# A hybrid decoder layer on eight cores: the convolution as 32 by 32 block products, with an order for it, and loads laid out by partition

## The chip, the cores and the metric

The program runs on one Trainium2 chip, on all 8 cores; each core computes one of the 8 sequences of the batch, without talking to the others. A core has TensorE for matrix products, VectorE, ScalarE and GpSimd for the rest, and DMA queues that are fed by GpSimd and by SyncE (SP). The metric is the device time of the slowest core, in microseconds, as a median of several executions. All cores run the same instructions.

## The reference

A layer of 1024 channels on 2048 tokens per core. One projection of x feeds three groups of heads: an mLSTM with a causal convolution of 4 taps per channel, a block-sparse attention with rotary, and an attention on 256 memory tokens. Their gated outputs go through one output projection and a layer norm. Cut to what the change touches:

```python
proj = x @ w_in
x_m, z_m, q_a, k_a, v_a, z_a, q_c, z_c = _split_cols(proj, IN_SPLITS)
x_conv = jax.nn.silu(_causal_conv(x_m, mlstm_conv_w, mlstm_conv_b))
q_m = _blockdiag(x_conv, mlstm_wq)
k_m = _blockdiag(x_conv, mlstm_wk)
v_m = _blockdiag(x_m, mlstm_wv)
gates = jnp.concatenate([q_m, k_m, v_m], axis=-1) @ mlstm_w_gates + mlstm_b_gates
...
def _causal_conv(x, w, b):
    ...
    for j in range(k_w):
        out = out + xp[:, j:j + s] * w[j]
    return out
```

Each channel of the convolution depends on that channel alone.

## The kernel before

The tokens of a core are cut into 4 tiles of 512 (j), the 1024 channels of x_m into 8 chunks of 128 (c). x arrives transposed, channels on partitions. A projection tile (`project`, lines 670 to 676) is 8 matmuls of 128 x 128 weights on 512 columns, accumulated in one of the eight PSUM banks; ScalarE or VectorE evacuates it as bfloat16. For x_m the destination is `XM`, 512 columns with 3 more ahead, which `carry` (the event `halo`) copies from the tile before.

The convolution (`conv`, line 687) uses TensorE too: `DIAG` holds for each chunk and tap a 128 x 128 matrix with the tap's weights on its diagonal, built by VectorE at the start (line 1391), and four matmuls with shifted views of `XM` accumulate one chunk. ScalarE applies SiLU with the bias (line 969) into `XC`. So there are 4 x 8 x 4 = 128 such matmuls. The gates of the mLSTM (`gate`, lines 698 and 699) are 64 matmuls per tile of tokens, 8 columns each, on all of `XC` and `XM`; VectorE and ScalarE make logarithms of them, TensorE sums them up (`cumulate`, lines 708 and 709), and only then can the chunks of 128 tokens run: `unit` (U, block-diagonal products and turns), `m_scores` (S), `m_num` (num), `m_delta` (D).

Everything is in one list, `make_plan`. Each engine goes through it in order and does its part of each event. In four segments, one per tile of tokens, `weave` mixes the mLSTM chunk events of tile j (`main`) with projections, convolutions and gates of later tiles (`fills[j]`), in proportion to costs in microseconds written beside the events (MM = 0.2147 for a wide matmul). After the four segments come the attention items, the output projection (line 881) and the norm. Banks are assigned along the list: an event takes the bank that has been free longest, and TensorE waits, when it starts, until the last user of that bank has given it back.

Weights come in groups of 512 output columns into three slots, x in 512 tokens into two; both are asked for by GpSimd (line 1451), with a cast from float32 to bfloat16 on the way, at events `ldw` and `ldx`, as soon as TensorE has finished the last product that reads the slot. In DRAM a group of `w_in` is 1024 rows with a pitch of 5120 floats, so that each partition reads eight pieces of 512 floats; `xT`, `w_kv` and `memT` are read in the same manner. `castwo` casts w_out to bfloat16 in DRAM in eight parts, and SP loads it (`ldwo`) into `WO` after the segments. SP also spills and loads the mLSTM outputs (`catm_s`) and the rotary angles (`trig_s`). The k and q projections are rotated: VectorE makes two products (lines 1146 to 1148) into `RT1` and `RT2`, GpSimd adds them (line 1491), and the next one waits until it has.

## Time and profile before

| | |
|---|---|
| median of 3 runs | 670.33 us (669.57 to 670.59) |
| the profiled execution | 669.63 us |
| its span on the slowest core (6) | 668.1 us |
| spans of the 8 cores | 662.0 to 668.1 us |
| TensorE busy | 620.4 us (93%) |
| VectorE, ScalarE, GpSimd busy | 419.2, 349.7, 162.0 us |

The span runs from the first to the last instruction of a core. All rows below are of core 6, in microseconds from the start of its span. In the profile PE is TensorE, PEld its weight loads, DVE VectorE, ACT ScalarE, POOL GpSimd, SP SyncE. "Idle before" is the time in which an engine had no work ahead of an instruction, with the instruction or transfer that ended it. PEclk is the granted clock of TensorE, where 1.00 is 2.4 GHz and 0.50 is 1.2 GHz.

### The profile page before, as it was taken

How to read it: one execution, taken by the hardware profiler on the slowest of the kernel's cores; microseconds unless marked ns; L12 is line 12 of the kernel's file. 1: busy time of each engine (PE TensorE's matmuls, PEld its weight loads, DVE VectorE, ACT ScalarE, POOL GpSimd, SP SyncE). 2: the span in 40 equal slices, each digit the busy share in tenths (PEclk: the TensorE clock that was granted, in tenths of full speed). 3: DMA queues.
4: the chain of work that ended last, by engine and by line, in shares of the span. 5: the costliest groups of instructions: out<-in, count | busy, mean ns of one | idle time of the engine just before them, and what ended most of it. 6: DMA issues, size and time to landing. Idle time of an engine off the chain costs nothing.

```text
span 668.1 us, 14026 instructions; the slowest of 8 cores (662.0 to 668.1 us)
## 1 busy us (share of the span) xinstructions
PE 620.4 (93%) x4336; PEld 347.9 (52%) x4416; DVE 419.2 (63%) x972; ACT 349.7 (52%) x670; POOL 162.0 (24%) x201
## 2 busy tenths in 40 slices
PE   3999999899899999997897998999999999999995
PEld 2455556455555565653443554554455555555542
DVE  5216557897668667986467668867443647343576
ACT  0466448375769775632256754441666455566400
POOL 8002123474125323773127110024000000000000
PEclk9999999999999999997899999999999999999998
DMA  9955639369987477689934999325401223111322
GB/s 111 169 83 66 109 36 139 40 76 177 120 139 102 127 94 98 85 140 186 187 43 112 268 231 179 124 92 95 64 1 64 98 94 127 65 64 65 127 95 95
DMA packets 44328, 73.25 MB, mean 110 GB/s; under 512 B 2528, under 2 KB 34400, under 8 KB 42720
## 3 DMA queue, kind: packets, MB, share of 16 engines
q0 software_dynamic: 34464, 36.18, 41.5%
q1 hardware_dynamic: 9792, 36.16, 16.2%
q8 instruction: 39, 0.64, 0.4%
q14 instruction: 33, 0.27, 0.1%
HBM read 93.83 MB, written 18.87 MB: 169 GB/s over the span
## 4 chain that ended last, share of the span: by engine, by line
PE 76%; DVE 6%; DMA 6%; issue 5%; ACT 4%; POOL 1%; DVEq 0%; ACTq 0%; POOLq 0%
PE ps L676 25%; PE ps L881 15%; PE ps L670 8%; PE ps L834 5%; DMA arena<-xT 4%; PE ps L687 4%; PE ps L798 4%; PE ps L800 3%; DMA arena<-w_in 2%; PE ps L764 2%; PE ps L752 1%; DVE arena L1326 1%; PE ps L846 1%; PE ps L730 1%; PE ps L742 1%
## 5 line engine op out<-in xcount | busy, mean ns | idle before, releaser
L676 PE MATMUL ps<-arena 128*128 128x512 bf16 x863 | 228.5, 384 | 7.8 <-DMA arena<-w_in 3.2
L1051 ACT ACTIVATE arena<-ps 128x512 bf16<-128x512 f32 (+1 forms) x176 | 100.9, 578 | 90.1 <-PE ps L800 36.5
L881 PE MATMUL ps<-arena 128*128 128x512 bf16 x493 | 122.3, 379 | 0.9 <-issue 0.2
L676 PEld LDWEIGHTS ps<-arena 128*128 128x128 bf16 x896 | 82.6, 99 | 63.3 <-issue 10.7
L670 PE MATMUL ps<-arena 128*128 128x512 bf16 x368 | 99.9, 379 | 4.9 <-DMA arena<-w_in 2.9
L881 PEld LDWEIGHTS ps<-arena 128*128 128x128 bf16 x512 | 47.9, 98 | 47.0 <-issue 0.2
L1491 POOL TENSOR_TENSOR arena<-arena 128x512 bf16<-128x512 f32 x32 | 40.6, 1267 | 125.3 <-DVE arena L1148 125.2
L834 PEld LDWEIGHTS ps<-arena 128*128 128x128 bf16 x672 | 51.0, 98 | 34.5 <-issue 1.8
L1249 DVE SCALAR_TENSOR_TENSOR arena<-arena,ps 128x257 f32<-128x257 f32 x120 | 52.5, 480 | 24.4 <-PE ps L752 23.7
L834 PE MATMUL ps<-arena 128*128 128x129 bf16 x672 | 66.6, 220 | 0.9 <-ACT arena L1051 0.8
L1497 POOL CAST arena<-arena 128x514 bf16<-128x514 f32 x60 | 37.3, 624 | 80.5 <-PE ps L764 72.1
L1007 ACT CAST arena<-ps 128x512 bf16<-128x512 f32 x64 | 37.0, 588 | 32.4 <-PE ps L730 23.3
L1355 DVE SCALAR_TENSOR_TENSOR arena<-arena,ps 128x512 f32<-128x512 f32 x32 | 21.9, 685 | 48.4 <-PE ps L881 47.6
L961 ACT CAST arena<-ps 128x512 bf16<-128x512 f32 (+1 forms) x60 | 34.5, 579 | 30.7 <-PE ps L676 24.1
L670 PEld LDWEIGHTS ps<-arena 128*128 128x128 bf16 x384 | 33.9, 97 | 28.9 <-issue 4.6
L798 PE MATMUL ps<-arena 128*128 128x512 bf16 (+1 forms) x121 | 45.0, 372 | 2.7 <-DVE arena L1326 2.7
L1168 DVE SCALAR_TENSOR_TENSOR arena<-arena,ps 128x512 bf16<-128x512 f32 x32 | 21.8, 687 | 37.1 <-ACT arena L940 37.1
L1023 ACT COPY arena<-ps 128x257 f32<-128x257 f32 x64 | 23.8, 371 | 38.4 <-PE ps L764 33.2
L1504 POOL TENSOR_TENSOR arena<-arena 128x512 bf16<-128x512 f32 x32 | 37.1, 1180 | 18.7 <-DVE arena L1297 18.6
L1451 POOL DMA_DIRECT2D arena<-w_in x22 | 19.4, 880 | 79.3 <-PE ps L676 51.7
L1326 DVE SCALAR_TENSOR_TENSOR arena<-ps,arena 128x128 bf16<-128x128 f32 x128 | 36.0, 344 | 1.2
L1239 DVE SCALAR_TENSOR_TENSOR arena<-ps,arena,triT 128x128 bf16<-128x128 f32 x64 | 22.2, 347 | 20.2 <-PE ps L742 20.0
(153 smaller groups left out, 927.3 us busy)
## 6 DMA issues: line engine op xcount, KB each, us to landing
arena<-w_in POOLq DMA_DIRECT2D x18, 1024.0 KB, 13.0
arena<-x SPq DMA_DIRECT2D x16, 512.0 KB, 4.0
arena<-xT POOLq DMA_DIRECT2D x7, 1024.0 KB, 24.9
y<-arena SPq DMA_DIRECT2D x14, 512.0 KB, 2.7
wob_s<-w_out POOLq DMA_DIRECT2D x8, 512.0 KB, 10.4
catm_s<-arena SPq DMA_DIRECT2D x4, 1024.0 KB, 12.3
arena<-wob_s SPq DMA_DIRECT2D x4, 1024.0 KB, 11.4
arena<-catm_s SPq DMA_DIRECT2D x4, 1024.0 KB, 7.1
```

Source lines behind the costliest of these rows:

```text
L670: mm = pe.matmul(ps[b][:], X[j % 2][:, kc, sl128[c]], WR[sl][:, kc, :], start=kc == 0, stop=kc == 7)
L676: mm = pe.matmul(ps[b][:], WR[sl][:, kc, cs], X[xslot(kind, j)[1]][:, kc, :], start=kc == 0, stop=kc == 7)
L798: mm = pe.matmul(ps[b][:, lo:512], KA[:, h, sl128[kc]], qa[:, h, lo:512], start=True, stop=not (selw or own))
L834: mm = pe.matmul(ps[b][:, o:o + 129], E[:, idx % 4, lo + k * P:lo + (k + 1) * P], v, start=quarter % 2 == 0 and (idx, kc) == first, stop=q ...
L881: mm = pe.matmul(ps[b][:], src, WO[:, kc, half * 512:(half + 1) * 512], start=kc == 0, stop=kc == 11)
L1007: act.copy(dst, src).then_inc(*bank.freed(("U", i, u)))
L1051: act.activation(out=E[:, idx % 4, lo:hi], in_=ps[BANK["s", idx]][:, lo:hi], func=AF.Exp, scale=SC128).then_inc(*bank.freed(("s", idx)))
L1249: dve.scalar_tensor_tensor(C32[:, h, dc, 0:257], C32[:, h, dc, 0:257], WX[i // 4 % 2][:, 48 + n:49 + n], ps[BANK["D", i, h, dc]][:, 0:257] ...
L1326: stt = dve.scalar_tensor_tensor(ON[:, g % 2, sl128[quarter]], views[b][:, quarter % 2, 0:128], RD[:, g % 2, quarter:quarter + 1], Z[T][:, ...
L1491: pool.tensor_tensor(dst, RT1, RT2, ALU.add).then_inc(*rot.inc(*key))
L1497: pool.tensor_copy(CBF[:, h, :, 0:257], C32[:, h, :, 0:257]).then_inc(*cbf.inc(i, h))
L1504: pool.tensor_tensor(CATM[j % 2][:, c, :], TG[:, ec, :], CATM[j % 2][:, c, :], ALU.mult).then_inc(*outm.inc(j, h, ec))
```

## The change

The convolution is made of 32 x 32 blocks. `DIAG` keeps only the diagonal of each 32 x 32 block, 128 x 32 per chunk and tap, built by three VectorE operations. A group is four chunks (half the channels): for each tap, chunk k and strip r of 32 partitions one matmul reads strip r of chunk 4g + k and writes partitions 32k to 32k + 31 of the bank of output chunk 4g + r. That is 64 matmuls per group, eight groups in all, and it turns strips and chunks around. The channels of x_m are therefore stored turned beforehand (`_turned`: columns of w_in, the taps, w_v, the v part of the gate weights), and come out of the convolution in their own order; the v unit writes its result with the strips put back.

Before, each chunk had an event `conv`, done by TensorE and ScalarE. Now one event `conv` per group is TensorE's, waits for all four x_m tiles of the group and for four banks, and ScalarE has an event `silu` per chunk. `make_plan` has a function `conv(g, j, beside)` that puts each `silu` and two quarters of other tiles after it in turn. The fills are written anew for it; the four k tiles of token tile 2 go from the fourth segment to the third, ahead of its convolution.

The inputs `xT`, `w_in`, `w_kv`, `memT` and `w_out` are laid out by partition on the host, so that a load reads one contiguous run per partition (16 KB of float32 for a group of weights or a tile of x, 8 KB for the half loads at the start). `wob_s` has two dimensions. `asked` puts the load of x of token tile 3 ahead of the weight load beside it. The load with n = 6, x of the third tile of tokens for the query pass, waits in addition until the last part of w_out is in `WO`.

```diff
-    def xs(j, cs, convs=()):
...
+    def conv(g, j, beside):
+
+        return [(8 * MM, ("conv", g, j))] + [x for k in range(4) for x in [(0, ("silu", 4 * g + k, j))] + beside[2 * k:2 * k + 2]] + beside[8:]
...
-    first += quarters(range(4, 8), (0, 1)) + [(0, ("gw",))] + convs(range(4))
-    first += quarters(range(4, 8), (2, 3)) + convs(range(4, 8))
-    first += [(0, ("pos0",)), (0, ("halo", 1))]
-    first += tile("xm", 0, 1)
...
+    first += quarters(range(4, 8), (0, 1)) + [(0, ("gw",))] + conv(0, 0, quarters(range(4, 8), (2, 3)))
+    first += conv(1, 0, []) + [(0, ("pos0",)), (0, ("halo", 1))]
+    plan += [e for _, e in first + gates(0, [xs(1, (0, 1)), xs(1, (2, 3, 4))])]
...
-        + [(0, ("halo", 3))] + gates(2, [tile("xm", c, 3) for c in range(4)]),
...
+        + [(0, ("halo", 3))] + xs(3, (0,)) + conv(1, 2, xs(3, (1,))) + gates(2, [xs(3, (2,)) + xs(3, (3,))[0:2], xs(3, (3,))[2:], xs(3, (4,))]),
...
-    xT_d = din("xT", [DM, NT])
+    xT_d = din("xT", [4, P, 8 * 512])
...
-    w_in_d = din("w_in", [DM, INW])
+    w_in_d = din("w_in", [INW // 512, P, 8 * 512])
...
+                def conv(g, j):
+                    w.wait_ge(*dw[g])
                     w.wait_ge(*(halo[j] if j else pads["xm"]))
-                    w.wait_ge(*bank.is_free(("xm", c, j)))
-                    acquire(b, ("conv", c, j))
+                    for c in range(4 * g, 4 * g + 4):
+                        w.wait_ge(*bank.is_free(("xm", c, j)))
+                    for r in range(4):
+                        acquire(BANK["conv", 4 * g + r, j], ("conv", 4 * g + r, j))
                     for tap in range(4):
-                        mm = pe.matmul(ps[b][:], DIAG[:, c, tap, :], XM[j % 2][:, c, tap:tap + 512], start=tap == 0, stop=tap == 3)
-                    mm.then_inc(*bank.filled(("conv", c, j)))
+                        for k in range(4):
+                            for r in range(4):
+                                rows, cols, c = sl32[r], sl32[k], 4 * g + k
+                                mm = pe.matmul(ps[BANK["conv", 4 * g + r, j]][cols, :], DIAG[rows, c, tap, :], XM[j % 2][rows, c, tap:tap + 512], start=tap == 0, stop=tap == 3)
+                                if tap == 3 and k == 3:
+                                    mm.then_inc(*bank.filled(("conv", 4 * g + r, j)))
...
+                        if n == 6:
+                            w.wait_ge(*d_wo[3]["w"])
+                    load(d_x[n % 2], (n,), flat(X[n % 2]), xT_d[n % 4])
```

TensorE, the first tile of tokens, with the semaphores that it waits for (`dw` the diagonals, `free` a bank given back, `d_w` and `d_x` loads). Before, from the first convolution on:

```order
L687 MATMUL ps<-arena 128x512 [waits dw,pads,free2]
L687 MATMUL ps<-arena 128x512 x3
L687 MATMUL ps<-arena 128x512 [waits dw,free3]
...
L687 MATMUL ps<-arena 128x512 [waits dw,free5]
L687 MATMUL ps<-arena 128x512 x3
L676 MATMUL ps<-arena 128x512 [waits d_w011]
L676 MATMUL ps<-arena 128x512 x15
L687 MATMUL ps<-arena 128x512 [waits dw,free6,free2]
```

Now:

```order
L689 MATMUL ps<-arena 32x512 [waits dw,pads,free2,free3,free4,free5]
L689 MATMUL ps<-arena 32x512 x63
L674 MATMUL ps<-arena 128x512 [waits d_w011]
L674 MATMUL ps<-arena 128x512 x15
L689 MATMUL ps<-arena 32x512 [waits dw,free6,free7,free0,free1,free2,free3]
L689 MATMUL ps<-arena 32x512 x63
L701 MATMUL ps<-arena 128x8 [waits gw,free4,free5,free2,free6,free3,free7]
```

The waits of four convolutions stand together ahead of the first, and the gates (L701) follow the second group directly.

ScalarE at the same place, copies of x_m (L961, now L964) and SiLU (L969, now L972), up to the logarithms of the gates (L985, now L988). Before:

```order
L961 CAST arena<-ps 128x512 x3
L969 ACTIVATE arena<-ps,convb_s 128x512 x4
L961 CAST arena<-ps 128x512 x3
L969 ACTIVATE arena<-ps,convb_s 128x512 x4
L961 CAST arena<-ps 128x512
L985 ACTIVATE arena<-arena 128x16
```

Now:

```order
L964 CAST arena<-ps 128x512 x3
L972 ACTIVATE arena<-ps,convb_s 128x512
L964 CAST arena<-ps 128x512
L972 ACTIVATE arena<-ps,convb_s 128x512
L964 CAST arena<-ps 128x512
L972 ACTIVATE arena<-ps,convb_s 128x512
L964 CAST arena<-ps 128x512
L972 ACTIVATE arena<-ps,convb_s 128x512 x5
L988 ACTIVATE arena<-arena 128x16
```

Copies and SiLU alternate now, and the copy of the next x_m tile no longer stands ahead of the gates.

VectorE at the k tiles of token tile 2 (three operations each, L1146 to L1148, now L1149 to L1151). Before, in the fourth segment, a v tile stands between two k tiles on TensorE, and on VectorE a piece reads:

```order
L1146 TENSOR_TENSOR arena<-ps,arena 128x512
L1147 TENSOR_TENSOR arena<-ps,arena 64x512
L1148 TENSOR_TENSOR arena<-ps,arena 64x512
L1254 BN_STATS arena<-arena 128x6
L1256 BN_AGGR arena<-arena 128x2
L1249 SCALAR_TENSOR_TENSOR arena<-arena,ps 128x257 x2
L1268 SCALAR_TENSOR_TENSOR arena<-arena 128x8 x2
L1270 TENSOR_TENSOR arena<-arena 128x16
L1272 TENSOR_TENSOR arena<-arena 128x16
L1275 SCALAR_TENSOR_TENSOR arena<-arena 128x16
L1239 SCALAR_TENSOR_TENSOR arena<-ps,arena,triT 128x128
L1146 TENSOR_TENSOR arena<-ps,arena 128x512
```

Now, in the third:

```order
L1149 TENSOR_TENSOR arena<-ps,arena 128x512
L1150 TENSOR_TENSOR arena<-ps,arena 64x512
L1151 TENSOR_TENSOR arena<-ps,arena 64x512
L1242 SCALAR_TENSOR_TENSOR arena<-ps,arena,triT 128x128
L1149 TENSOR_TENSOR arena<-ps,arena 128x512
L1150 TENSOR_TENSOR arena<-ps,arena 64x512
L1151 TENSOR_TENSOR arena<-ps,arena 64x512
L1257 BN_STATS arena<-arena 128x6
L1259 BN_AGGR arena<-arena 128x2
L1252 SCALAR_TENSOR_TENSOR arena<-arena,ps 128x257 x2
L1230 TENSOR_TENSOR arena<-ps,arena 128x512 x2
L1149 TENSOR_TENSOR arena<-ps,arena 128x512
```

The k tiles have moved ahead and closer together.

## Rows read from the trace of the kernel before

**Rows 1.** The page: the span, and each engine's busy us (share) and instructions.

```profile
span 668.1 us, 14026 instructions; the slowest of 8 cores (662.0 to 668.1 us)
...
PE 620.4 (93%) x4336; PEld 347.9 (52%) x4416; DVE 419.2 (63%) x972; ACT 349.7 (52%) x670; POOL 162.0 (24%) x201
```

**Rows 2.** The page, the chain that ended last, by engine.

```profile
PE 76%; DVE 6%; DMA 6%; issue 5%; ACT 4%; POOL 1%; DVEq 0%; ACTq 0%; POOLq 0%
```

**Rows 3.** Waits of TensorE: us in total, times, longest.

```profile
PE ps L674 <- DMA arena<-w_kv: 4.4, 1, 4.4
PE ps L676 <- DMA arena<-w_in: 3.2, 1, 3.2
PE ps L708 <- ACT arena L987: 3.1, 3, 1.1
...
PE ps L676 <- DMA arena<-xT: 2.8, 1, 2.8
```

**Rows 4.** Timeline: start, us, instruction, count, [idle before <- what ended it].

```profile
14.34 13.00 PE L676 MATMUL ps<-arena 128*128 128x512 bf16 x47 [3.20 <-DMA arena<-w_in]
...
290.34 0.94 POOL L1451 DMA_DIRECT2D arena<-w_kv  x1
...
307.03 1.86 PE L674 MATMUL ps<-arena 128*128 128x512 bf16 x4 [4.35 <-DMA arena<-w_kv]
...
326.00 0.59 PE L676 MATMUL ps<-arena 128*128 128x512 bf16 x2 [2.78 <-DMA arena<-xT]
...
342.47 0.92 POOL L1451 DMA_DIRECT2D arena<-w_in  x1 [0.83 <-PE ps L676]
...
355.32 1.89 PE L670 MATMUL ps<-arena 128*128 128x512 bf16 x8 [2.73 <-DMA arena<-w_in]
```

**Rows 5.** Windows: stretch, length, PE, PEld, DVE, ACT, POOL busy, PEclk, DMA, GB/s.

```profile
241.00:300.00 59.00, 56.45 (x392) 33.37 (x398) 48.32 (x107) 34.51 (x68) 32.74 (x36) 1.00 0.80 112
...
307.00:313.00 6.00, 5.97 (x17) 2.53 (x18) 3.98 (x10) 0.96 (x2) 2.72 (x4) 0.50 1.05 124
...
326.00:330.00 4.00, 4.00 (x17) 1.98 (x18) 1.26 (x3) 0.00 (x0) 0.00 (x0) 0.57 1.15 170
```

**Rows 6.** The chain in order of time: start, us, what.

```profile
2.50 11.60 DMA arena<-w_in
...
27.34 3.46 PE ps L687 x16
...
296.25 29.51 DMA arena<-xT
```

**Rows 7.** Timeline of TensorE, gate matmuls, the first and last of 47 rows.

```profile
39.45 0.17 PE L698 MATMUL ps<-arena 128*128 128x8 bf16 x1
...
40.60 0.17 PE L698 MATMUL ps<-arena 128*128 128x8 bf16 x1
```

**Rows 8.** Line 698, weight loads: ns min/median/max, first and last start.

```profile
L698 PEld LDWEIGHTS ps<-arena x128: 94/95/99, 39.1 to 239.4; 128*128 128x128 bf16 x128
```

**Rows 9.** TensorE's groups: busy us, mean ns of one, idle before.

```profile
L687 PE MATMUL ps<-arena 128*128 128x512 bf16 x124 | 31.3, 379 | 0.2
```

**Rows 10.** ScalarE's groups, x_m copies and SiLU, in the same form.

```profile
L961 ACT CAST arena<-ps 128x512 bf16<-128x512 f32 x58 | 33.8, 587 | 30.5 <-PE ps L676 24.1 <-PE ps L670 4.7 <-PE ps L674 1.6
...
L969 ACT ACTIVATE arena<-ps,convb_s 128x512 bf16<-128x512 f32 x32 | 21.6, 687 | 14.6 <-PE ps L687 12.1 <-DVE arena L1297 1.2 <-remote 1.1
```

**Rows 11.** Timeline of TensorE, the running sums of token tile 0.

```profile
43.79 0.37 PE L708 MATMUL ps<-arena,U 128*128 128x16 f32 x2 [1.00 <-ACT arena L987]
```

**Rows 12.** Timeline of VectorE, first and last of four k tiles in succession.

```profile
277.10 0.69 DVE L1146 TENSOR_TENSOR arena<-ps,arena 128x512 f32<-128x512 f32 x1
...
288.34 0.69 DVE L1146 TENSOR_TENSOR arena<-ps,arena 128x512 f32<-128x512 f32 x1
```

**Rows 13.** DMA queues (q0 GpSimd's, q1 SP's): packets, MB, share of 16 engines.

```profile
q0 software_dynamic: 34464, 36.18, 41.5%
q1 hardware_dynamic: 9792, 36.16, 16.2%
```

More of the change, by code:

```diff
@@ L174, in queries, with asked @@
         return [e for c, cc in zip(cs, ccs) for e in tile("q", c, j) + tile("qc", cc, j)]
+    def asked(ev, n):
+        k = max(k for k, e in enumerate(ev) if e[1][0] == "ldw")
+        return ev[:k] + [(0, ("ldx", n))] + ev[k:]
     def with_angles(ev, js):
@@ new lines, in make_plan @@
+    first += conv(1, 0, []) + [(0, ("pos0",)), (0, ("halo", 1))]
+    plan += [e for _, e in first + gates(0, [xs(1, (0, 1)), xs(1, (2, 3, 4))])]
+    fills = [
+        with_angles(conv(0, 1, xs(1, range(5, 8))) + tile("zm", 0, 0) + conv(1, 1, tiles("zm", 0)[4:]), (0,)) + [(0, ("halo", 2))] + with_angles(tiles("zm", 1), (1,)) + gates(1, [kv(0, (c,)) for c in (0, 1)]),
+        kv(0, (2, 3)) + [(0, ("ldx", 2))] + asked(kv(1, range(4)), 3) + with_angles(xs(2, range(5)) + conv(0, 2, xs(2, range(5, 8))), (2,))
+        + [(0, ("halo", 3))] + xs(3, (0,)) + conv(1, 2, xs(3, (1,))) + gates(2, [xs(3, (2,)) + xs(3, (3,))[0:2], xs(3, (3,))[2:], xs(3, (4,))]),
+        xs(3, range(5, 8)) + with_angles(tiles("zm", 2), (3,)) + tiles("k", 2) + conv(0, 3, tile("zm", 0, 3) + tile("zm", 1, 3)) + conv(1, 3, half_tiles("zm", 0, 3)[8:])
+        + gates(3, [tile("zm", 4, 3) + tile("zm", 5, 3)[0:2], tile("zm", 5, 3)[2:], tile("zm", 6, 3), tile("zm", 7, 3)]),
+        [(0, ("ldm",))] + tiles("v", 2) + [(0, ("ldx", 4))] + tiles("km", 0) + tile("k", 0, 3) + tile("k", 1, 3) + tile("v", 0, 3) + tile("k", 2, 3) + tile("k", 3, 3)
@@ L538, in build_nc @@
         sl128 = [slice(i * P, (i + 1) * P) for i in range(16)]
+        sl32 = [slice(32 * r, 32 * r + 32) for r in range(4)]
         TWO_PI = 2.0 * np.pi
@@ L615, in uses @@
                 return own if a[0] == HEADS[g][0] else [], own if a[0] == HEADS[g][-1] else []
-            if kind in ("ot", "conv", "cum", "U", "S", "num", "tr", "sg", "sT"):
+            if kind == "conv":
+                return [("conv", 4 * a[0] + k, a[1]) for k in range(4)], []
+            if kind == "silu":
+                return [], [("conv",) + a]
+            if kind in ("ot", "cum", "U", "S", "num", "tr", "sg", "sT"):
                 return [ev], [ev]
@@ L1448, in _, with flat @@
                 w = Waits(pool)
+                def flat(t):
+                    return t.rearrange("p a b -> p (a b)")
                 def load(s, label, dst, src):
@@ L1646, in _ @@
                             w.wait_ge(*d_cats[3])
-                        sp.dma_start(out=WO[:, k0:k0 + 4, :], in_=wob_d[:, k0:k0 + 4, :]).then_inc(*d_wo[part].inc("w"))
+                        sp.dma_start(out=WO[:, k0:k0 + 4, :].rearrange("p a b -> p (a b)"), in_=wob_d[:, 1024 * k0:1024 * k0 + 4096]).then_inc(*d_wo[part].inc("w"))
                     elif kind == "pos0":
@@ L1683, in build, with _turned, _grouped @@
     return build_nc(counts)
+def _turned(a, axis):
+    a = np.asarray(a, dtype=np.float32)
+    s = a.shape
+    return np.swapaxes(a.reshape(s[:axis] + (2, 4, 4, s[axis] // 32) + s[axis + 1:]), axis + 1, axis + 2).reshape(s)
+def _grouped(a, n):
+    a = np.asarray(a, dtype=np.float32)
+    kc = a.shape[0] // P
+    a = a.reshape(kc, P, a.shape[1] // n, n).transpose(2, 1, 0, 3)
+    return np.ascontiguousarray(a.reshape(a.shape[0], P, kc * n))
 def _prep_shared(inp):
```

85 lines of the change are left out of this document (36 added, 49 removed).

## The prediction, made before the changed kernel ran

> **What bounds the kernel now.** I read the page's busy times first: TensorE is busy 620.4 of 668.1 us, VectorE 419.2, ScalarE 349.7 [rows 1]. The reader is to see one engine with hardly a gap, and no second one near it. The chain of work that ended last says the same: 76% of it is TensorE, 6% is DMA [rows 2]. So two things can shorten the kernel: less work on TensorE, or fewer of its 48 us without work. Third, the table of waits shows who makes it wait in the middle of the program: weights and x that come late (4.4, 3.2 and 2.8 us) and, three times, the gate chain before the running sums (3.1 us together) [rows 3]. The timeline places the late loads: the first matmul on x starts at 14.34 after 3.20 us without work; w_kv is asked for at 290.34 and used at 307.03 after 4.35; x is waited for until 326.00 (2.78); w_in asked for at 342.47 is used at 355.32 after 2.73 [rows 4]. The windows show what such a wait costs behind it: from 307 to 313 the granted clock is 0.50, its lower level, from 326 to 330 it is 0.57 on average [rows 5]. The change works on both: 128 convolution matmuls, and the loads.
>
> **Part 1, the convolution.** The chain has 16 of its matmuls, each with a weight load, in 3.46 us [rows 6], 216 ns each. There are eight such groups (4 tiles of tokens, 2 halves): 27.7 us on TensorE. In their place come 8 times 64 matmuls of 32 rows by 32 columns, still 512 columns of x each. No row of before has one. The floor comes from the narrowest matmuls there are: of the gate matmuls, 47 rows of the timeline run from 39.45 to 40.60, 46 steps in 1.15 us, 25 ns per pair of load and matmul [rows 7], and their weight loads are 128 wide [rows 8]. That bounds issue, not streaming, since they move 8 columns. A tile's own four taps in turn need 4 x 216 = 0.86 us per group, less than 64 x 25 ns = 1.60 us, if all sixteen tiles of the array run beside each other. The ends are therefore 1.60 us per group (an issue floor) and 64 x 216 ns = 13.8 us (nothing beside anything). I take 1.60, the row that has the same pairs of instructions: 8 x (3.46 - 1.60) = **-14.9 us**.
>
> Going from whole-array to small-tile matmuls may cost the tail of the last one. A 512-column matmul lasts 379 ns [rows 9] and the next starts after 216, so 0.16 us, at 16 edges: 0 to 2.6 us. I take half, **+1.3**. The Trainium skill, TensorEngine Tiling (Array Packing), section Key Properties, says that a change of tiling mode drains TensorE; by it the term would be the whole 2.6, which no row of before can show.
>
> **Part 2, where the groups stand.** In the first tile of tokens the second group now needs all four x_m tiles and is followed by the gates at once; before, two quarters of a tile and a whole x_m tile of the next tokens stood between. ScalarE has four SiLU of 0.69 and three copies of 0.59 between the groups [rows 10], 4.5 us, while TensorE has 3.45 us of projections: a wait of some 0.9. Behind the second group the gates wait for four SiLU, 4 x 0.69 and a start, 2.9 us. Summed up: from the first group to the running sums it was 27.34 to 43.79 [rows 6, 11], 16.4 us, with 1.00 us of wait. It becomes 1.6 + 3.45 + 0.9 + 1.6 + 2.9 + 1.6 (64 gate matmuls of 25 ns) + 3.45 (two tiles, which now cover the 1.00) = 15.5. That is 0.9 less, where part 1 counted 3.7: **+2.8**. A wait of 2.9 us may bring the lower clock: the one of 2.78 did, the one of 2.73 did not [rows 4, 5]. The former had six 512-column matmuls at 427 ns in place of 216, 1.3 us; half of it is **+0.6**.
>
> Before the third gates (token tile 2) one x_m tile and a few small products, 2.9 us of TensorE, stand beside four SiLU and three copies of ScalarE, 4.4 us: +1.5. Before the running sums of tiles 2 and 3 stands half a tile more than before, 0.86 us each against waits of about 1: -1.7. Together **-0.2**.
>
> A group takes four of the eight PSUM banks at a time and gives them back one SiLU at a time, so the projections and chunk products beside it turn over in four banks. From 241 to 300 VectorE is busy 48.3 of 59 us [rows 5], and part 1 takes TensorE time out of just such stretches. I allow **+2** (0 to 8) for it. The k projections of tile 2 now stand four in a row. Each holds VectorE for three operations and then waits for GpSimd's rotation of the one ahead; where k tiles follow each other closely their starts are at 277.10 and 288.34 with two between, 3.75 us each [rows 12], and TensorE makes one in 1.72 plus the work woven in, some 2.5. Four times 1.2 us pile up in front of the next group: 5 us at most, of which four tiles' banks hide the greater part: **+2** (0 to 5). The diagonals shrink from eight VectorE operations to three, and all of them lie in the wait for the first load: nothing.
>
> **Part 3, the loads.** GpSimd's queue wrote 36.18 MB in 34464 packets at 41.5% of 16 engines: 0.415 x 16 x 668.1 / 34464 = 129 ns per packet of 1.05 KB, read as float32, so 16 bytes a ns. SP's queue: 177 ns per 3.69 KB, 21 bytes a ns [rows 13]. With one run of 8 or 16 KB per partition the packets can be as long as SP's, and the time per byte fall to 16/21 = 0.78, or not at all if memory is what holds them. There is a second effect: the long loads share their engines with SP's spills, and a packet of 1 KB against one of 3.7 KB gets the smaller part of an engine. The Trainium skill, DMA: Bandwidth & Descriptors, section Queues, rings and completion order, says that each engine goes round its queues packet by packet; by that rule alone the late loads would gain more than 0.78 gives.
>
> The first load took 11.60 us [rows 6]; at 0.78 of its 9 or so of transfer it lands some 2 us earlier, and I take **-1.6** (0 to -3). The w_kv load needs 16.7 us (290.34 to 307.03) and has 12.3 before it is missed: 0.78 gives 13.0. x needs 29.51 [rows 6] and had 27.0; at 0.78 it needs 23.0, but 4.35 us of wait and 2.5 us of slow clock in those 27.0 go as well, so 20.1 are left and up to 3 us of wait remain, or none by equal shares. The third, 12.8 us at 0.78, is 10.0 against 10.1. At stake are 4.35 + 2.78 + 2.73, and twelve wide matmuls of the 17 from 307 to 313 (12 x 0.211 = 2.5 us) and six after 326 (1.3) at the slow clock: 13.7. I take **-11.5**, with 0 and -13.7 as ends.
>
> The x of token tile 2 for the query pass is asked for after the last part of w_out has landed. On GpSimd's queue only three loads stand behind it, all for products of tiles that come a whole stage later: cost nothing; if that cover were gone it would show as a wait of TensorE for xT or w_in after 400 us, of up to the 12 us that such a load takes.
>
> **The sum.** -14.9 + 1.3 + 2.8 + 0.6 - 0.2 + 2 + 2 - 1.6 - 11.5 = -19.5 us. The rows are of a run of 669.63 us (span 668.1), 0.7 under the median of 670.33. From the median: 650.8, said as **651**.
>
> **The rivals.**
> - *The pipelines eat it.* Banks and VectorE take the upper ends (8 and 5 in place of 2 and 2): +9, 660. For it: 82% on VectorE. Against: of the long waits in the middle none is for VectorE [rows 3].
> - *The loads come no sooner*, since eight cores pull on memory at once: -1.6 and -11.5 fall away, 664. For it: a packet's mean of 129 ns may be memory's, not the packet's. Here the change does not do what its layout is for.
> - *One tile at a time in a strip of 32 rows.* If a weight load must wait for the running matmul of its own rows, each of four strips has 16 pairs of 216 + 25 ns in turn, 3.86 us per group in place of 1.60: +18, 669. The projections speak against it: they load 128 x 128 weights beside a running matmul on the same rows, at 216 ns for both. The Trainium skill, TensorE: Matmul & The Clock Gate, section Packing small matmuls, states that loads overlap only with matmuls of other row groups; by that rule the result would be this one.
> - *Slower: the small matmuls stream one after another.* 13.8 us per group in place of 1.60, +98: 749. It decides from a pair of 25 + 19.5/0.512 = 63 ns upward: there all that the change wins is gone. For it: no row shows two matmuls side by side. Against: nothing but the four-fold and sixteen-fold independence of operands and banks.
>
> **How the numbers follow.** Forecast 0.60, pipelines 0.15, loads 0.12, strips 0.06, one after another 0.04, and 0.03 for a stall that I don't see. The forecast's own range is 642 (drains, waits and piles at nothing, all loads in time) to 658. With the next two cases, 642 to 665; that leaves out 0.13 and the tails. Two tenths of a per cent is about what can be told from no change (669.0 to 671.7). Faster: 0.60 + 0.15 + 0.12 and half of strips, 0.90. Same 0.03, slower 0.07.
>
> **What would show it.** Right: each group of 64 small matmuls spans about 1.6 us from its first start to the next work; the waits for w_kv, xT and w_in in the middle are under 2 us in all, and no stretch from 300 to 330 has a clock of 0.5; a wait of about 3 us for ScalarE before the first gates; GpSimd's queue has far fewer and longer packets and a smaller share. Wrong: a group of 3 us or more; packets still of 1 KB; new waits of TensorE for VectorE beside the k tiles of tile 2, or for a bank beside a group.

## The result, and the profile after

The changed kernel took 681.79 us (680.27 to 682.45), the kernel before 670.13 (669.57 to 670.59) beside it: a ratio of 1.0169 (95% interval 1.0151 to 1.0188). Forecast were 651 and a range of 642 to 665. It is 11.7 us slower, where 19 us less were expected. In the runs below a few executions show a lower granted clock on one or both halves of the chip and take some per cent longer; ratios leave these out and medians in microseconds do not, so the two need not divide out.

The page of the changed kernel, slowest core 4, answers to [rows 1, 2, 13]:

```profile
span 679.7 us, 14867 instructions; the slowest of 8 cores (667.5 to 679.7 us)
...
PE 615.4 (91%) x4800; PEld 343.1 (50%) x4800; DVE 415.3 (61%) x967; ACT 348.6 (51%) x670; POOL 149.9 (22%) x201
...
q0 software_dynamic: 6048, 36.18, 32.1%
q1 hardware_dynamic: 9792, 36.16, 15.6%
...
PE 72%; DVE 9%; DMA 8%; issue 5%; ACT 3%; POOL 1%; DVEq 0%; ACTq 0%; POOLq 0%; SPq 0%
```

TensorE is busy 5 us less, but the span is 11.6 longer: its time without work rose from 48 to 64 us, and the chain goes over VectorE and DMA more than before. GpSimd's queue has a sixth of the packets and 32.1% in place of 41.5%.

Its waits of TensorE answer to [rows 3]: us in total, times, longest.

```profile
PE ps L720 <- DVE arena L1385: 7.0, 1, 7.0
PE ps L689 <- DVE arena L1157: 6.2, 1, 6.2
PE ps L701 <- ACT arena L972: 5.9, 2, 3.2
PE ps L674 <- DMA arena<-w_in: 5.0, 3, 2.9
PE ps L670 <- DMA arena<-memT: 4.9, 1, 4.9
PE ps L674 <- DVE arena L1151: 4.7, 1, 4.7
PE ps L689 <- DVE arena L1252: 4.1, 1, 4.1
```

The first wait is the start's, 7.4 us in the kernel before. The waits for w_kv and xT are gone. Of the 5.0 for w_in 2.85 are the start's too (3.20 before), so in the middle 9.9 us of waits for loads became 2.2 for w_in and 4.9 for memT. In their place stand others: the second convolution group waits for a copy by VectorE (L1157), the gates (L701) twice for four SiLU (L972), a group (L689) for VectorE behind the k tiles, and k_m for memT. These stand at places where the order was changed. The 4.7 us for the rotation (L1151) have a load behind them, as the chain below shows.

The timeline of the first token tile, TensorE, then of VectorE (start, us, instruction, [idle before <- what ended it]) shows both the good and the bad:

```profile
13.56 5.08 PE L674 MATMUL ps<-arena 128*128 128x512 bf16 x16 [2.85 <-DMA arena<-w_in]
...
26.82 0.38 PE L674 MATMUL ps<-arena 128*128 128x512 bf16 x1
27.12 1.14 PE L689 MATMUL ps<-arena 32*32 32x512 bf16 x64
28.19 3.63 PE L674 MATMUL ps<-arena 128*128 128x512 bf16 x16
...
34.01 1.10 DVE L1186 TENSOR_TENSOR arena<-arena 128x256 f32<-128x256 f32 x3 [9.47 <-DMA arena<-wg]
...
36.84 0.68 DVE L1157 CAST arena<-ps 128x512 bf16<-128x512 f32 x1
...
37.97 1.94 PE L689 MATMUL ps<-arena 32*32 32x512 bf16 x64 [6.15 <-DVE arena L1157]
...
42.61 0.17 PE L701 MATMUL ps<-arena 128*128 128x8 bf16 x1 [2.71 <-ACT arena L972]
...
44.32 5.05 PE L674 MATMUL ps<-arena 128*128 128x512 bf16 x16
...
49.21 0.29 PE L711 MATMUL ps<-arena,U 128*128 128x16 f32 x2
```

64 block products take 1.07 us from the first start to that of the next projection, against 3.46 for the 16 wide ones [rows 6]. But the second group comes 6.15 us late. VectorE does the last x_m copy behind the preparation of the gate weights, for which it stood 9.47 us waiting for `wg`. Behind the wait the group lasts 1.94 us and sixteen projections 5.05 in place of 3.63. The running sums start at 49.21; before it was 43.79 [rows 11].

Windows of the changed kernel (stretch, length, busy us of PE, PEld, DVE, ACT, POOL, then PEclk, DMA share, GB/s):

```profile
0.00:50.00 50.00, 29.84 (x294) 15.80 (x295) 11.21 (x22) 12.20 (x20) 13.63 (x40) 0.90 0.73 121
...
307.00:313.00 6.00, 5.72 (x40) 3.04 (x38) 0.88 (x2) 0.96 (x2) 1.85 (x4) 1.00 0.98 169
303.00:345.00 42.00, 34.56 (x207) 18.12 (x205) 26.64 (x56) 11.87 (x25) 17.32 (x21) 0.88 0.91 188
```

and of 303 to 345 in the kernel before:

```profile
303.00:345.00 42.00, 35.03 (x177) 17.67 (x181) 24.43 (x52) 15.23 (x29) 13.07 (x15) 0.88 0.80 132
```

The stretch 307 to 313, at 0.50 before [rows 5], has the full clock, yet 303 to 345 is at 0.88 with 7 us without work in both kernels: on these two cores, the slowest of each, another wait took the place of those for w_kv and x. The chain in order of time names the load behind it, `trig_s`, and two more ahead of this stretch (start, us, what):

```profile
19.95 13.96 DMA arena<-wg
267.23 12.61 DMA arena<-memT
302.57 12.34 DMA arena<-trig_s
```

Three loads of 12 to 14 us each lie on the chain: `wg` and the rotary table `trig_s` are SP's, and memT is GpSimd's but has lost the tiles that stood ahead of its use. The same load of `trig_s` landed after 3.4 us on core 6 of the kernel before. On the seven other cores of the changed kernel it took 4.8 to 6.6 us; the slowest core is the one where it took 12.3, though core 3, with 6.6, is only 0.8 us shorter. The issues by kind (KB, median us from issue to landing), after:

```profile
arena<-w_in POOLq DMA_DIRECT2D x18, 1024.0 KB, 10.6
...
arena<-xT POOLq DMA_DIRECT2D x7, 1024.0 KB, 14.2
...
arena<-wg SPq DMA_DIRECT2D x1, 384.0 KB, 14.0
```

and before:

```profile
arena<-w_in POOLq DMA_DIRECT2D x18, 1024.0 KB, 13.0
...
arena<-xT POOLq DMA_DIRECT2D x7, 1024.0 KB, 24.9
...
arena<-wg SPq DMA_DIRECT2D x1, 384.0 KB, 7.7
```

GpSimd's loads land earlier and SP's `wg` lands 6.3 us later. Not all of the first is the layout's: in e1 below, which has the new order and the old layout, w_in takes 11.5 us and xT 17.1, so the greater part of both drops came with the order and the hold. `wg` takes 7.9 us there, so its delay is the layout's.

### The profile page after: what moved, and what is told of

Read it like the earlier page. It is cut to its first block, busy times and chain, and to the rows that moved or that the text cites. A ratio compares the mean times of both kernels' runs of the same rounds, so it can differ in the third digit from the quotient of the medians.

```text
span 679.7 us, 14867 instructions; the slowest of 8 cores (667.5 to 679.7 us)
## 1 busy us (share of the span) xinstructions
PE 615.4 (91%) x4800; PEld 343.1 (50%) x4800; DVE 415.3 (61%) x967; ACT 348.6 (51%) x670; POOL 149.9 (22%) x201
## 3 DMA queue, kind: packets, MB, share of 16 engines
q0 software_dynamic: 6048, 36.18, 32.1%
q1 hardware_dynamic: 9792, 36.16, 15.6%
## 4 chain that ended last, share of the span: by engine, by line
PE 72%; DVE 9%; DMA 8%; issue 5%; ACT 3%; POOL 1%; DVEq 0%; ACTq 0%; POOLq 0%; SPq 0%
PE ps L674 23%; PE ps L884 15%; PE ps L668 7%; PE ps L837 5%; PE ps L801 4%; PE ps L803 2%; DMA arena<-w_in 2%; DMA arena<-wg 2%; DMA arena<-memT 2%; DMA arena<-trig_s 2%; PE ps L767 2%; PE ps L755 2%; DVE arena L1151 1%; DVE arena L1150 1%; PE ps L689 1%
## 5 line engine op out<-in xcount | busy, mean ns | idle before, releaser
L674 PE MATMUL ps<-arena 128*128 128x512 bf16 x896 | 238.6, 386 | 10.8 <-DMA arena<-w_in 5.0
L884 PE MATMUL ps<-arena 128*128 128x512 bf16 x512 | 125.4, 379 | 0.0
L674 PEld LDWEIGHTS ps<-arena 128*128 128x128 bf16 x896 | 81.9, 99 | 67.6 <-issue 18.4
L668 PE MATMUL ps<-arena 128*128 128x512 bf16 x384 | 104.9, 384 | 1.2 <-DVE arena L1242 1.0
L1252 DVE SCALAR_TENSOR_TENSOR arena<-arena,ps 128x257 f32<-128x257 f32 x120 | 52.5, 480 | 24.2 <-PE ps L755 22.1
L964 ACT CAST arena<-ps 128x512 bf16<-128x512 f32 (+1 forms) x60 | 34.7, 582 | 36.1 <-PE ps L674 26.8
L801 PE MATMUL ps<-arena 128*128 128x512 bf16 (+1 forms) x128 | 47.7, 372 | 2.6 <-DVE arena L1329 2.6
L1149 DVE TENSOR_TENSOR arena<-ps,arena 128x512 f32<-128x512 f32 x32 | 22.0, 688 | 22.6 <-PE ps L674 10.4
## 6 DMA issues: line engine op xcount, KB each, us to landing
arena<-w_in POOLq DMA_DIRECT2D x18, 1024.0 KB, 10.6
catm_s<-arena SPq DMA_DIRECT2D x4, 1024.0 KB, 11.5
```

The costliest lines, as they stand in the source:

```text
L668: mm = pe.matmul(ps[b][:], X[j % 2][:, kc, sl128[c]], WR[sl][:, kc, :], start=kc == 0, stop=kc == 7)
L674: mm = pe.matmul(ps[b][:], WR[sl][:, kc, cs], X[xslot(kind, j)[1]][:, kc, :], start=kc == 0, stop=kc == 7)
L801: mm = pe.matmul(ps[b][:, lo:512], KA[:, h, sl128[kc]], qa[:, h, lo:512], start=True, stop=not (selw or own))
L884: mm = pe.matmul(ps[b][:], src, WO[:, kc, half * 512:(half + 1) * 512], start=kc == 0, stop=kc == 11)
L1252: dve.scalar_tensor_tensor(C32[:, h, dc, 0:257], C32[:, h, dc, 0:257], WX[i // 4 % 2][:, 48 + n:49 + n], ps[BANK["D", i, h, dc]][:, 0:257] ...
```

## The experiments

Ratios are to the kernel before, on the same chip, with 95% intervals; 1% is 6.7 us. Runs with "again" in the name repeat one on another chip. The diffs show the main lines, cut to what differs.

### Which part costs: layout, products, order

**e1**: the changed kernel with DRAM layout and loads of the kernel before; the hold on x stays.

```diff
-    w_in_d = din("w_in", [INW // 512, P, 8 * 512])
+    w_in_d = din("w_in", [DM, INW])
...
-load(d_x[n % 2], (n,), flat(X[n % 2]), xT_d[n % 4])
+load(d_x[n % 2], (n,), X[n % 2][:], xT_v[:, :, 512 * (n % 4):512 * (n % 4) + 512])
```

> The changed kernel with its loads read as before (rows of 512 floats with a pitch), the block products and their order kept. Theory A (long packets of GpSimd's queue starve SP's loads): the trace after shows TensorE waiting 6.2 us behind the gate weights of the start (their 384 KB took 14.0 us against 7.7), 4.7 and 2.2 us behind the rotary table of the query pass (12.3 us to land), and slow clock behind each. With the old reads both loads land in their old times: these waits (13 us and some 5 us of slow clock) go, while 4 to 10 us of waits for x and w_kv come back: 668 to 675, faster than the 681.8 after by 1% or more, GpSimd's queue back at 34464 packets. Theory B (the loads are no worse, the new order is what costs): 682 or more, since only help is taken away.

Measured 682.25 us, ratio 1.0182 (1.0153 to 1.0211): the same as the changed kernel. Waits of TensorE on its slowest core:

```profile
PE ps L680 <- DMA arena<-w_in: 8.7, 3, 3.0
...
PE ps L676 <- DMA arena<-memT: 6.6, 1, 6.6
...
PE ps L680 <- DMA arena<-xT: 3.1, 1, 3.1
...
PE ps L695 <- DVE arena L1163: 1.2, 1, 1.2
```

Loads are late again (8.7, 6.6, 3.1), but the wait for the x_m copy fell from 6.2 to 1.2, since `wg` lands after 7.9 us. The wait of 4.7 us for the rotation is gone as well, since `trig_s` lands after 4.4 us (3.2 to 4.9 on the eight cores). On the slowest cores the new layout saves 8.5 us of waits for loads by GpSimd (18.4 in e1, 9.9 in the changed kernel) and adds 9.7 us behind loads by SP. In this order gain and loss of the layout cancel.

**e2**: the layout alone in the kernel before, without the hold on x (the reverse of e1's diff).

```diff
-    xT_d = din("xT", [DM, NT])
+    xT_d = din("xT", [4, P, 8 * 512])
```

> The kernel before with the new layout of its inputs alone. Theory A: the gate weights come some 6 us late here too, but only the last of the first eight convolutions stands behind them, so TensorE waits some 4 us there; the rotary table comes late for the first q tile, 3 to 5 us; against that the waits for w_kv, x and w_in of before (9.9 us and their slow clock) are mostly gone. 664 to 674, no clear change. Theory B: only the gain is left, 656 to 662.

Measured 676.44 us, 1.0102 (1.0054 to 1.0150), slower than before. Waits on the slowest core:

```profile
PE ps L875 <- DMA arena<-wob_s: 12.4, 1, 12.4
```

The output projection waits 12.4 us for w_out, which SP loads while GpSimd's x passes. SP's spill just ahead of it took 29.4 us here, and 15.7 at the same place in e17.

**e12 and e17**: e2 with the hold.

```diff
+                        if n == 6:
+                            w.wait_ge(*d_wo[3]["w"])
```

> The kernel before with the new layout and with the hold on x of the third token tile, the convolution and the order as before. Without the hold (e2) it took 676.44, with a wait of 12.4 us for w_out on the slowest core. Theory (the load of x takes the engines from SP's loads of w_out in that place, and the hold gives them back): the 12.4 us wait is gone, 664 to 670. Rival (the layout costs by slowing SP's other loads, gate weights and the rotary table, and w_out is one of many): 672 to 676.

> e12 once more (the kernel before with the new layout and the hold on x), on another chip. Its ratio was 0.9942 with a wide interval, which is that of the mended order with the block products (0.9941 and 0.9949). If the layout with its hold makes the whole gain of the mended kernel, this stays at 0.992 to 0.996, and block products and mended order together are worth nothing beyond it. If the block products carry part of it, this is 0.998 or more.

Measured 0.9942 (0.9909 to 0.9975) and 0.9944 (0.9923 to 0.9964; 666.76 us). The wait for w_out is gone, and layout with hold make the kernel 3.8 us faster with nothing else changed. Between e2 and e17 the hold makes 10.6 us. No run has the hold without the new layout in this order, so how the 3.8 divides is not shown.

**e8**: the changed kernel without the hold.

```diff
-                        if n == 6:
-                            w.wait_ge(*d_wo[3]["w"])
```

> The changed kernel without the wait that holds the x load of the query pass for token tile 2 until w_out is in. In the layout alone (e2) the slowest core waited 12.4 us for a part of w_out. Theory A in its smaller form (long packets of GpSimd's queue push SP's loads back where both are in flight): that wait comes here too, some cores longer by 5 to 12 us: 684 to 692. If the wait is without effect, 682.

Measured 689.13 us, 1.0274 (1.0254 to 1.0295), 7 us more. Its chain in order of time:

```profile
374.78 25.07 DMA catm_s<-arena
402.88 19.14 DMA arena<-ln_b
```

SP's spill takes 25 us and the load behind it 19, where the changed kernel has 13.7 and 10.3 at the same place, and TensorE waits 5.5 us for VectorE, which waits for that load.

**e3**: the changed kernel with 128 x 128 diagonals, 16 matmuls a group, in the changed order.

```diff
-                        for k in range(4):
-                            for r in range(4):
-                                rows, cols, c = sl32[r], sl32[k], 4 * g + k
-                                mm = pe.matmul(ps[BANK["conv", 4 * g + r, j]][cols, :], DIAG[rows, c, tap, :], XM[j % 2][rows, c, tap:tap + 512], ...)
+                        for c in range(4 * g, 4 * g + 4):
+                            mm = pe.matmul(ps[BANK["conv", c, j]][:], DIAG[:, c, tap, :], XM[j % 2][:, c, tap:tap + 512], ...)
```

> The changed kernel with its order, events and loads, but each convolution group made of 16 matmuls of 128 x 128 on diagonals as before (channels not turned). It measures what the block products give by themselves. A group of 64 block products spans 1.07 us to the next work in the trace after, one of 16 wide ones 3.46: 8 x 2.4 = 19 us more work for TensorE. If the block products' gain reaches the end in full, 701; if half of it was eaten by waits that they lengthen (four banks, four SiLU in a row, VectorE), 690. Under 685 would mean that the order's waits hide nearly all of the gain.

Measured 694.74 us, 1.0377 (1.0337 to 1.0416). So the block products give 2.08%, 13.9 us, and layout, hold and order together cost 25.3. Over e17, which differs in the order alone, that is 29 us.

### Which places of the order

**e4**: the k tiles of token tile 2 back in the fourth segment. **e5**: the gate weights prepared after the last copy. **e6**: other tiles ahead of the gates as cover, in tiles 0 and 2.

```diff
-with_angles(tiles("zm", 2), (3,)) + tiles("k", 2) + conv(0, 3,
+with_angles(tiles("zm", 2), (3,)) + conv(0, 3,
...
-[(0, ("ldm",))] + tiles("v", 2) + [(0, ("ldx", 4))]
+[(0, ("ldm",))] + kv(2, range(4)) + [(0, ("ldx", 4))]
```

```diff
-quarters(range(4, 8), (0, 1)) + [(0, ("gw",))] + conv(0, 0, quarters(range(4, 8), (2, 3)))
-first += conv(1, 0, [])
+quarters(range(4, 8), (0, 1)) + conv(0, 0, quarters(range(4, 8), (2, 3)))
+first += [(0, ("gw",))] + conv(1, 0, [])
```

```diff
-(0, ("halo", 1))]
-gates(0, [xs(1, (0, 1)), xs(1, (2, 3, 4))])
+(0, ("halo", 1))] + xs(1, (0, 1))
+gates(0, [xs(1, (2,)), xs(1, (3, 4))])
...
-xs(3, (0,)) + conv(1, 2, xs(3, (1,))) + gates(2, [xs(3, (2,)) + xs(3, (3,))[0:2], xs(3, (3,))[2:], xs(3, (4,))])
+xs(3, (0,)) + conv(1, 2, xs(3, (1, 2))) + gates(2, [xs(3, (3,)), xs(3, (4,)), xs(3, (5,))])
```

> The changed kernel with the four k tiles of token tile 2 back in the fourth segment, each with its v tile, everything else kept. Theory C (moving them took the cover from the memT load and piled up VectorE): the wait for memT (4.9 us on the slowest core, 3.0 on the fastest) and the waits for VectorE ahead of the first convolution group of tile 3 (4.1, then 0.5 and 0.6) go, with their slow clock: 670 to 675. If the k tiles cost nothing where they are, 682.

> The changed kernel with VectorE's step on the gate weights moved behind its copy of the last x_m tile of the first tokens; nothing else. Theory D (the order costs: in the changed kernel the second convolution group needs all four x_m copies, and VectorE does the last of them behind the gate weights, which it waits for until 34 us): the wait of 6.2 us ahead of the second group goes, the gates start near 37.5 in place of 42.8, and the 16 projections at the low clock behind them (427 ns in place of 216, 3.4 us) may be back at the high one: 673 to 677. If the start is not on the path to the end or the wait only moves to the gates, 681 or 682.

> The changed kernel with one more thing between the second convolution group and the gates: for tile 0 two x_m tiles of the next tokens ahead of the gates and one behind, for tile 2 one x_m tile more ahead of the gates. Theory D: TensorE's two waits for SiLU ahead of the gates (3.2 and 2.7 us) go, at the price of up to 1 us each ahead of the running sums; with less slow clock 674 to 678. If these waits are hidden by something later, 682.

Measured: e4 676.22 us, 1.0091 (1.0061 to 1.0122); e5 677.30, 1.0103 (1.0070 to 1.0136); e6 674.65, 1.0062 (1.0044 to 1.0079). Below the changed kernel's ratio that is 5.2, 4.4 and 7.2 us. In e4 no wait for memT is left, and none of 4.7 us behind the rotary table, but a new one:

```profile
PE ps L733 <- ACT arena L934: 5.7, 1, 5.7
```

**e7 and e14**: all three, the "mended order".

> The changed kernel with three mends together: the k tiles of token tile 2 back, the gate weights later, the cover ahead of the gates. If they add up (-5.6 as measured for the k tiles, -6, -5): 663 to 667, faster than the kernel before by up to 1%. If another wait takes their place (the loads of x, w_kv and w_in that TensorE then reaches sooner): 668 to 674.

> The mended order (e7) once more, beside e13 and e15. It had a ratio of 0.994 to the kernel before. Expected: 0.991 to 0.997, and 13 to 17 us below e13.

> The changed kernel once more, as the measure for the three beside it on the same chip. It took 681.79 us against 670.13, a ratio of 1.017. Expected: 1.014 to 1.020.

Measured: e7 666.59 us, 0.9941 (0.9920 to 0.9961); e14 667.25, 0.9949 (0.9931 to 0.9967), beside the changed kernel again at 682.6, 1.0161 (1.0123 to 1.0198). The mended kernel is 3.4 to 4.0 us faster than the kernel before, 0.5 to 0.6%, with both intervals clear of 1. The timeline of e14 at the place shown above reads:

```profile
27.82 1.14 PE L689 MATMUL ps<-arena 32*32 32x512 bf16 x64
29.11 3.40 PE L674 MATMUL ps<-arena 128*128 128x512 bf16 x15 [0.16 <-issue]
33.67 1.13 PE L689 MATMUL ps<-arena 32*32 32x512 bf16 x64 [1.16 <-DVE arena L1157]
34.96 3.40 PE L674 MATMUL ps<-arena 128*128 128x512 bf16 x15 [0.16 <-issue]
38.19 0.17 PE L701 MATMUL ps<-arena 128*128 128x8 bf16 x1
...
42.69 0.36 PE L711 MATMUL ps<-arena,U 128*128 128x16 f32 x2 [1.00 <-ACT arena L990]
```

1.16 us of wait in place of 6.15, none ahead of the gates, and running sums 6.5 us earlier than in the changed kernel. (One of 16 projection records is missing in two rows.)

**e11**: in e7, two of those k tiles moved forward again, one beside each group of token tile 3.

```diff
-conv(0, 3, tile("zm", 0, 3) + tile("zm", 1, 3)) + conv(1, 3, half_tiles("zm", 0, 3)[8:])
+conv(0, 3, tile("zm", 0, 3) + tile("k", 0, 2)) + conv(1, 3, tile("zm", 1, 3) + tile("k", 1, 2) + tile("zm", 2, 3) + tile("zm", 3, 3))
```

> The mended order (e7), but two of the k tiles of token tile 2 stand beside the two groups of token tile 3, one each, with z_m tiles between. Theory (what the moved k tiles cost was their pile on VectorE and the lost cover of memT and w_kv; two apart cost neither, and one z_m tile less waits for ScalarE beside each group): 664 to 667, no worse than e7. Rival (any k tile ahead of the fourth segment takes cover from memT, w_kv and x): 668 to 672, with a wait for memT or w_kv of 2 us or more.

Measured 679.15 us beside 672.50 for the kernel before, 1.0079 (1.0047 to 1.0111), 9 us worse than e7. Neither account fits: no wait for memT, w_kv or x is among the long ones, but on the slowest core

```profile
PE ps L737 <- DVE arena L1151: 9.0, 1, 9.0
```

TensorE's turns of the chunks (L737) wait 9 us for a rotated tile on VectorE. This is not at the two moved tiles but in the fourth segment, at 307 to 316 us, and behind it stands SP's rotary table again. VectorE's timeline and the chain:

```profile
313.79 0.69 DVE L1149 TENSOR_TENSOR arena<-ps,arena 128x512 f32<-128x512 f32 x1 [10.28 <-DMA arena<-trig_s]
```

```profile
298.58 14.98 DMA arena<-trig_s
```

On the eight cores this load took 7.7 to 15.6 us; the two with 15.0 and 15.6 are the two longest cores (677.1 and 674.5 us), and the two with 7.7 and 7.9 the two shortest (664.6 and 664.3). In e14 it took 4.1 to 7.8, and with the old layout (e15) 3.3 to 5.1. So the new place of the two tiles let the first tile that needs the table come before the table. No run has this order with the old layout, which would separate the two.

### What is the layout worth once the order is mended

**e9 and e15**: the mended order with e1's edit; the hold stays in both.

```diff
-    w_in_d = din("w_in", [INW // 512, P, 8 * 512])
+    w_in_d = din("w_in", [DM, INW])
```

> The mended order (e7) with the DRAM layout and the loads of the kernel before. Theory (layout nets to nothing in any order: GpSimd's long packets speed its own loads and push SP's back): 664 to 669 us, e7 measured 666.59. Rival (in the changed order the gain of the layout hid behind other waits, and the mended order sets it free): the waits for w_kv, x and w_in in the middle come back, 671 us or more, and up to 678 with the 11.5 us that the prediction gave to the loads.

> e9 once more (the mended order, loads as before), since e9 and e7 were measured on different chips: ratios 1.0073 and 0.9941, 9 us apart, against the 0 to 2 us that my theory gave. If the layout is worth nothing, this comes within 2 us of e14; if it is worth what the two ratios say once the order leaves TensorE no other waits, 7 to 11 us above e14.

Measured: e9 1.0073 (1.0034 to 1.0111); e15 1.0069 (1.0045 to 1.0092; 674.91 us) beside e14's 0.9949. Here the layout is worth 8 us. That refutes my expectation in e9 that it nets to nothing in any order. e15's waits:

```profile
PE ps L680 <- DMA arena<-w_in: 11.7, 5, 3.6
...
PE ps L680 <- DMA arena<-xT: 3.0, 2, 2.1
```

against 6.5 for w_in and none above 1.0 for xT in e14. In the mended order a `wg` of 13.6 us costs nothing, as the copy no longer stands behind it.

### What the products give, and in which order of strips

**e10 and e18**: the mended order with e3's edit.

```diff
-        DIAG = view(195632, [P, 8, 4, 32])
+        DIAG = view(195632, [P, 8, 4, P])
```

> The mended order (e7) with the 128 x 128 diagonals in place of the 32 x 32 blocks, 16 matmuls of 216 ns per group. Theory (a group costs 3.46 us in place of 1.07, and the mended order has no waits left that the longer groups would fill): 8 x 2.4 = 19 us more, 683 to 687. Rival (part of the 19 us lies beside ScalarE's SiLU and copies whatever the order is, as in the changed kernel, where the same edit cost 13): 677 to 681.

> e10 once more (the mended order with 128 x 128 diagonals), on the same chip as e17. Its ratio was 1.0282. The count of TensorE's time, 8 x 2.4 = 19 us, gives 1.023 over the mended kernel's 0.9945. Expected 1.022 to 1.030; under 1.015 would mean that e10 was disturbed. Over e17 it shows what the order that the block products need costs by itself.

Measured: e10 1.0282 (1.0226 to 1.0339), e18 1.0253 (1.0220 to 1.0286; 687.02 us). Over e14 the second is 3.04%, 20.4 us: the count of 8 x 2.4 = 19 is met. But over e17, which differs from it in order alone, it is 3.09%, 20.7 us. With wide products, even the mended order costs what the block products bring. A piece of it can be seen in the windows from 190 to 260, of e17, then e18, then e14:

```profile
190.00:260.00 70.00, 68.58 (x543) 41.05 (x541) 47.69 (x127) 50.03 (x98) 25.62 (x35) 1.00 0.61 109
```

```profile
190.00:260.00 70.00, 59.31 (x458) 33.88 (x464) 40.77 (x106) 39.42 (x80) 22.75 (x30) 0.93 0.45 83
```

```profile
190.00:260.00 70.00, 57.87 (x572) 34.59 (x579) 42.86 (x113) 46.09 (x91) 22.92 (x31) 0.95 0.38 79
```

In this stretch TensorE is without work for 1.4 us in e17, and for 10.7 and 12.1 in the mended order. ScalarE's timeline in e14:

```profile
226.08 0.60 ACT L934 ACTIVATE arena<-ps 128x512 bf16<-128x512 f32 x1 [6.37 <-DMA catm_s<-arena]
```

The z_m tiles beside the group of token tile 3 need a buffer that SP is still spilling, and ScalarE's SiLU and copies queue behind that one instruction. TensorE's longest wait there is 4.85 us in e14 and 6.88 in e18, both for this evacuation (L934, in e18 L931). With the old layout (e15) it is 3.65, so the layout is not what makes it. The rest of the 12.1 us are waits of under 2 us, and no run moved the z_m tiles.

**e16**: the mended kernel with the two inner loops exchanged.

```diff
-                        for k in range(4):
-                            for r in range(4):
+                        for r in range(4):
+                            for k in range(4):
```

> The mended order (e7) with the two inner loops of the block products exchanged: four matmuls in a row read the same strip of 32 partitions and write four strips of four different chunks' columns. If a weight load must wait for the running matmul of its own rows, a group costs up to 64 x 60 ns = 3.9 us, 8 x 2.8 = 22 us more than e14. If all sixteen tiles run beside each other whatever the order, the group stays at 1.1 us and the time within 1 us of e14. A strip that can keep only one matmul at a time while the others idle would give 64 x 216 ns = 13.8 us a group, 100 us more.

Measured 666.80 us, 0.9941 (0.9918 to 0.9964), as e14. Its timeline:

```profile
27.81 1.14 PE L689 MATMUL ps<-arena 32*32 32x512 bf16 x64
28.88 3.63 PE L674 MATMUL ps<-arena 128*128 128x512 bf16 x16
```

1.07 us again: four pairs in a row on one strip do not wait for each other.

### The parts in one table

Differences of ratios times 670 us; each from kernels that differ in that part alone, with intervals of some 1.5 to 3 us to either side. The columns add up by the way the parts are taken, so the sum confirms nothing. Another sequence of steps gives other parts: taken last, in e1 and e15, the layout is worth 0 and 8 us.

| part | in the changed order | in the mended order |
|---|---|---|
| block products | -13.9 (after, e3) | -20.4 (e14, e18) |
| layout and hold, order of before | -3.8 (e17) | -3.8 (e17) |
| order, with wide products | +29.0 (e3, e17) | +20.7 (e18, e17) |
| sum | +11.3 | -3.5 |

## Why the prediction was wrong, by its own steps

- **What bounds the kernel**: TensorE, and that held. But the reading "no second engine near it" was taken for room. The waits came from single instructions on engines busy 61% and 51%, and from loads that these waited for, not from a full engine.
- **Part 1, -14.9 and +1.3**: right in kind, under in size. A group costs 1.07 us, not 1.60, since the 25 ns pair [rows 7] was no floor for small tiles. It is 0.21 above the 0.86 us that a tile's own four taps need. From the last wide start ahead (26.82) to the next behind (28.19) are 1.37 us, with 0.22 for a wide matmul's own step: no drain of 0.16 at each edge beyond the 1.15 that is left. The Trainium skill, TensorEngine Tiling (Array Packing), section Key Properties, has a drain there; what there is of it is within those 1.15 us. In the changed order only 13.9 of 19 us reach the end, in the mended 20.4.
- **Part 2, the order, +7.2 in all: the step that failed, with +29.0 measured (wide products, changed order). The first token tile, +2.8 and +0.6, is where it failed first.** I gave the second group a wait of 0.9, for ScalarE's copies. Its last copy is VectorE's, and stands there behind the gate weights, whose `wg` I had not followed: 6.15 us. The wait for four SiLU was 2.71 for my 2.9. From the first group to the running sums it was 22.1 us (27.12 to 49.21) for my 15.5: 5.3 of the excess is that wait, and 1.4 (5.05 for 3.63 us) the slower projections behind it.
- **Third gates, -0.2**: wrong. The gates of tile 2 wait 3.2 us for four SiLU, although I had counted +1.5 there; the cover in both places is worth 7.2 (e6).
- **k tiles pile up, +2 (0 to 5)**: 4.1 us of wait for VectorE behind them, and what I had left out: the same tiles covered memT's 12.6 us, and their going left 4.9 us of it. On the slowest core it also let the rotation come before its table, 4.7 us more; e11 has this at its largest. Taking the tiles back gives 5.2 (e4), while a wait of 5.7 on z_m comes in. I priced where they went and not where they left.
- **Four banks, +2**: not separated. What of the order's 29 us e4 to e6 do not take back includes it: after mending, 20.7 remain (e18 over e17). The windows put 9.3 of them between 190 and 260 us, where 6.9 us of wait stand behind one spill. The rest stays open. A group that is tied to four banks and four copies cannot be put into the order of before, so the order's cost with small products was not measured by itself.
- **Part 3, the loads, -1.6 and -11.5**: the factor 0.78 came near. From the profile's page, 0.321 x 16 x 679.7 / 6048 = 577 ns per packet of 6.0 KB, 12.0 as float32, is 21 bytes a ns, SP's rate. But part of this is the order's. Where the layout is the main difference, the queue's share times the span falls to 0.82 (before to e17), 0.85 (e1 to the changed kernel) and 0.87 (e15 to e14); e17 has the hold besides. At the start the first matmul on x came 0.8 us sooner (13.56 for 14.34), but the first group only 0.2 (27.12 for 27.34), where I took 1.6. The waits for w_kv and xT went. Wrong was that the step had only this side. The Trainium skill, DMA: Bandwidth & Descriptors, section Queues, rings and completion order, says that an engine goes round its queues packet by packet; I used it for GpSimd's gain. With packets of 6 KB in place of 1 KB its other face fits too: `wg` 7.7 to 14.0 us. That the packets' length does this, and not another property of the layout, is argued and not shown. The layout was worth 3.8 us with the hold in the order of before, 0 in the changed one, 8 in the mended.
- **The hold, "cost nothing"**: no cost shows, and it saves 7 us with the new layout (e8), 10.6 in the order of before (e2, e17). I did not ask what the load would run into without it.
- **The rivals**: one pair at a time in a strip is refuted by the 1.07 us of a group, with the strips in turn and four times in a row (e16). The Trainium skill, TensorE: Matmul & The Clock Gate, section Packing small matmuls, has weight loads overlap only with matmuls of other row groups; 3.9 us a group is my estimate by that rule, and the trace does not agree with it. "Pipelines eat it" was the right family, at +9 where 22 more than my terms were needed. My rival on the slower side was the small matmuls themselves; the slower side came from the order, which I had no rival for.

In sum: -13.9 for -13.6, +29.0 for +7.2, -3.8 for -13.1, which is +11.3 for -19.5.

## What to carry to other kernels

When an instruction needs four inputs and four buffers at once, find for each of the four which engine delivers it and what is queued ahead of it there, down to the load that this waits for; the last of them sets the wait, however idle the engines are. Price a moved step at the place that it leaves as well: what it covered there is bare. Ask it for each core: in e11 the two longest are those where one load landed last. And when one queue's packets grow, look at every small load of the other queue whose user has no slack, and hold back the long load that nobody waits for yet.

## What the runs showed of the hardware

- A pair of 32 x 32 weight load and 512-column matmul starts every 17 ns on average (1.07 us for 64, at the higher clock), whether the strips of rows alternate or repeat (the changed kernel, e16), below the 25 ns of the 128-wide pairs with 8 columns [rows 7].
- Packets of GpSimd's casting loads grow with the contiguous run that they read: 34464 of 1.05 KB became 6048 of 6.0 KB for the same 36.18 MB.
- SP's loads beside them slow down. With the layout as the only difference `wg` takes 7.9 and 14.0 us (e1 and the changed kernel), 7.6 and 13.6 (e15 and e14), and the first load of `trig_s` 3.2 to 4.9 and 4.8 to 12.3 us over the eight cores (e1 and the changed kernel).
- A 1 MB spill beside one more 1 MB load of x took 25.1 us (e8), and 13.7 at the same place with that load held back (the changed kernel).
